# Second block: key tiles padded to 128 rows, moved memsets, own-bank waits for two units

### What does this kernel compute?

```python
def second_block(x, attn_pre_norm, w_in, ...):
    for i in range(DEPTH):                       # DEPTH = 2
        h = rms_norm_2(x, attn_pre_norm[i])      # x: 1 x 512 x 1024
        z = h @ w_in[i]
        aq, ak, av, conv_u, gdn_qkv, gdn_gate, gdn_a, gdn_b = jnp.split(z, offsets, axis=-1)
        y_attn = dilated_attention_mixer(aq, ak, av, positions)   # 4 heads of 64, rotary on q and k
        y_conv = conformer_conv_mixer(conv_u, ...)
        y_gdn = gated_deltanet_mixer(gdn_qkv, gdn_gate, gdn_a, gdn_b, ...)   # 4 heads of 128
        mix = jnp.concatenate([y_attn, y_conv, y_gdn], axis=-1)
        x = x + rms_norm_2(mix @ w_out[i], attn_post_norm[i])
        h = rms_norm_2(x, ffn_pre_norm[i])
        f = (jax.nn.silu(h @ w_gate[i]) * (h @ w_up[i])) @ w_down[i]
        x = x + rms_norm_2(f, ffn_post_norm[i])
```

### What was edited?

The key tiles no longer hold two heads in 64 rows each. Each head gets a tile of 128 rows in which the other head's rows are zero: `keys_exact` (fp32, in the place of `gv`) and `keys_high` (fp32r). The score matmuls then contract over 128 rows with the query tile of both heads. VectorE writes the zeros behind unit 4 (`other_halves`, four memsets of 64x512), does the last step of a key tile's rotation as two operations of 64 rows, and ScalarE rounds each head's tile by itself. The gate rows are contracted over 128 partitions instead of 16, behind one more memset. The layer's other memsets move from ahead of the first `project` to behind unit 7 (`fixed_parts`). In the first layer ScalarE loads its table and makes `rstd` ahead of one of its weight roundings. TensorE waits, ahead of units 4 and 5 and ahead of the wide pairs, for the bank that it writes next only; the wide pairs take their banks in another order at the first input tile.

```diff
@@ -325,6 +325,9 @@
 
 
         with ExitStack() as on:
+            with ExitStack() as padded:
+                sb("before_padded", [P, GH + 2, SEQ], on=padded)
+                padded_keys = sb("padded_keys", [P, 2, SEQ], F32R, on=padded)
             gq, gk, gv = (sb(n, [P, GH, SEQ], on=on) for n in ("gq", "gk", "gv"))
             with ExitStack() as core:
                 kbeg, kout, vb = (sb(n, [P, GH, TB, P], on=core) for n in ("kbeg", "kout", "vb"))
@@ -359,6 +362,8 @@
                     ("a", "ax", "e", "l", "g", "beta", "gc", "egc", "dg", "egl", "beg", "b")}
             expa = sb("expa", [P, GH], on=on)
             eg_last = sb("eg_last", [P, GH, NCH], on=on)
+        keys_high = [qkr2[:, NA, :], qkr2[:, NA + 1, :], padded_keys[:, 0, :], padded_keys[:, 1, :]]
+        keys_exact = gv
         p1, mrs2, msq2 = dm, kb, sqt
         p1c = dm[:, 0, :].rearrange("p (a n) -> p a n", a=2)
         xd, xdT = gk[:, :, 0:TB * HB], gk[:, :, TB * HB:2 * TB * HB]
@@ -698,13 +703,13 @@
         def _(pe):
             pe.sem_inc(unit_done.sem, 2)
 
-            def unit(v, s, kt, rhs_hi, rhs_lo, wait_rhs):
+            def unit(v, s, kt, rhs_hi, rhs_lo, wait_rhs, freed=0):
 
                 def product(k, w, r, start=False, stop=False):
                     return pe.matmul(ps[:, ACC[s], :], w[s][:, k, :], r[:, k, :], start=start, stop=stop)
 
                 pe.wait_ge(w_hi_ready.sem, v * 2 + (s + 1))
-                pe.wait_ge(acc_free.sem, v * 2 + (s + 1))
+                pe.wait_ge(acc_free.sem, v * 2 + (s + 1) - freed)
                 for k in range(kt - 1):
                     wait_rhs(k, s)
                     product(k, whi, rhs_hi, start=k == 0)
@@ -790,11 +795,13 @@
                     slot, pair = (k // 2) % 2, v + k // 4
                     before(k)
                     if k == 0:
-                        pe.wait_ge(acc_free.sem, v * 2 + 2)
+                        pe.wait_ge(acc_free.sem, v * 2 + 1)
                     if k % 2 == 0:
                         pe.wait_ge(w_lo_ready.sem, pair * 2 + (slot + 3))
                     wait_rhs(k, 0)
-                    for o in range(4):
+                    for o in ((0, 2, 3, 1) if k == 0 else range(4)):
+                        if k == 0 and o == 1:
+                            pe.wait_ge(acc_free.sem, v * 2 + 2)
                         bank, w = ps[:, WIDE[o], :], 4 * (k % 2) + columns[o]
                         pe.matmul(bank, whi[slot][:, w, :], h_hi[:, k, :], start=k == 0, stop=False)
                         pe.matmul(bank, whi[slot][:, w, :], h_lo[:, k, :], start=False, stop=False)
@@ -1119,7 +1126,7 @@
 
 
                 def scores(h, b):
-                    t, r = h // 2, 64 * (h % 2)
+                    t = h // 2
                     if h == 0 and b == 0:
                         pe.wait_ge(c2_cast.sem, 5 * 16)
                         pe.wait_ge(qkr2_ready.sem, qkr2_ready.at(L, 2 * NA - 1))
@@ -1127,8 +1134,7 @@
                         pe.wait_ge(S2_used.sem, S2_used.at(L, 2 * h + b - 1))
                     for i in range(2):
                         qb = 2 * b + i
-                        pe.matmul(ps[:, STAT[i], :], qkr2[r:r + 64, t, qb * P:(qb + 1) * P], qkr2[r:r + 64, NA + t, :],
-                                  start=True, stop=False)
+                        pe.matmul(ps[:, STAT[i], :], qkr2[:, t, qb * P:(qb + 1) * P], keys_high[h], start=True, stop=False)
 
                 def scores_masked(b):
                     for i in range(2):
@@ -1139,10 +1145,10 @@
 
                 def scores_turned(h, kt):
 
-                    t, r, n, q0 = h // 2, 64 * (h % 2), h * TB + kt, kt * P
+                    t, n, q0 = h // 2, h * TB + kt, kt * P
                     if n >= 2:
                         pe.wait_ge(E2_ready.sem, E2_ready.at(L, n - 2))
-                    pe.matmul(ps[:, ROT[kt % 2], q0:], za[r:r + 64, NA + t, kt * P:(kt + 1) * P], za[r:r + 64, t, q0:],
+                    pe.matmul(ps[:, ROT[kt % 2], q0:], keys_exact[:, h, kt * P:(kt + 1) * P], za[:, t, q0:],
                               start=True, stop=False)
 
                 def maxima_taken(h, kt):
@@ -1204,12 +1210,11 @@
                         pe.wait_ge(ya_ready.sem, ya_ready.at(L, AH - 1))
                     else:
                         pe.wait_ge(eg_ready.sem, eg_ready.at(L, h - 1))
-                    n = 4 * GH
-                    pe.matmul(ps[:, ROT[0], :], gate_pick[0:n, h:h + 1].to_broadcast([n, P]), gate_rows[0:n, :],
+                    pe.matmul(ps[:, ROT[0], :], gate_pick[:, h:h + 1].to_broadcast([P, P]), gate_rows[:],
                               start=True, stop=True).then_inc(grow_ready.sem, 1)
                     if h >= 1:
                         pe.wait_ge(kb_ready.sem, kb_ready.at(L, h - 1))
-                    pe.matmul(ps[:, ROT[1], :], gate_pick[0:n, GH + h:GH + h + 1].to_broadcast([n, P]), gate_rows[0:n, :],
+                    pe.matmul(ps[:, ROT[1], :], gate_pick[:, GH + h:GH + h + 1].to_broadcast([P, P]), gate_rows[:],
                               start=True, stop=True).then_inc(brow_ready.sem, 1)
                     if h >= 1:
                         pe.wait_ge(turned_used.sem, turned_used.at(L, h - 1))
@@ -1253,7 +1258,7 @@
 
                 for i in range(2, N_IN2):
                     if i >= 4:
-                        unit(V + i // 2, i % 2, KD, h_hi, h_lo, lambda k, s: None)
+                        unit(V + i // 2, i % 2, KD, h_hi, h_lo, lambda k, s: None, 2 if i < 6 else 0)
                     if i == 4:
                         gate_columns()
                     if i == 6:
@@ -1866,8 +1871,11 @@
                 if L == 0:
                     hi_next(V + 1, 0, KD)
                     hi_next(V + 1, 1, KD)
+                    logs_and_exps()
+                    act.wait_ge(stat_ready.sem, stat_ready.at(G, 0))
+                    order.settle()
+                    order.told(rs(rstd[:], ps[:, STAT[0], :], DM), rstd_ready, G, 0)
                     hi_next(V + 2, 0, KD)
-                    norm_rstd(G)
                 NCOL = TB * GH
                 flat = lambda n: cols[n][:].rearrange("p t h -> p (t h)")
 
@@ -1979,7 +1987,12 @@
                     if 0 <= i - 3 < 2 * NA:
 
                         act.wait_ge(rope2_ready.sem, rope2_ready.at(L, i - 3))
-                        order.told(act.activation(qkr2[:, i - 3, :], za[:, i - 3, :], ACT.Copy), qkr2_ready, L, i - 3)
+                        if i - 3 < NA:
+                            order.told(act.activation(qkr2[:, i - 3, :], za[:, i - 3, :], ACT.Copy), qkr2_ready, L, i - 3)
+                        else:
+                            h = 2 * (i - 3 - NA)
+                            order.step(act.activation(keys_high[h], keys_exact[:, h, :], ACT.Copy))
+                            order.told(act.activation(keys_high[h + 1], keys_exact[:, h + 1, :], ACT.Copy), qkr2_ready, L, i - 3)
                     if i == 8:
                         gates()
                     if i == 11:
@@ -2624,15 +2637,24 @@
                         order.step(dve.tensor_tensor(gate_pick[:, n * GH:(n + 1) * GH], of[0], of[1], ALU.add))
                 dve.wait_ge(rstd_ready.sem, rstd_ready.at(G, 0))
 
-                order.step(dve.memset(zp[:, :, 0:GT - 1], 0.0))
-                order.step(dve.memset(ypad[:, :, 0:CT - 1], 0.0))
-                for i in range(NA):
-                    order.step(dve.memset(vaug2[:, 2 * i, :, 64:128], 1.0))
-                    ins = dve.memset(vaug2[:, 2 * i + 1, :, 0:64], 1.0)
-                    if i == NA - 1:
-                        order.told(ins, v2ones_ready, L, 0)
-                    else:
-                        order.step(ins)
+                def fixed_parts():
+
+                    order.step(dve.memset(zp[:, :, 0:GT - 1], 0.0))
+                    order.step(dve.memset(ypad[:, :, 0:CT - 1], 0.0))
+                    order.step(dve.memset(gate_rows[:].bitcast(F32), 0.0))
+                    for i in range(NA):
+                        order.step(dve.memset(vaug2[:, 2 * i, :, 64:128], 1.0))
+                        ins = dve.memset(vaug2[:, 2 * i + 1, :, 0:64], 1.0)
+                        if i == NA - 1:
+                            order.told(ins, v2ones_ready, L, 0)
+                        else:
+                            order.step(ins)
+
+                def other_halves():
+
+                    for h in range(AH):
+                        r = 64 * (h % 2)
+                        order.step(dve.memset(keys_exact[64 - r:128 - r, h, :], 0.0))
 
                 def project(i, dst):
                     if i < 3:
@@ -2702,7 +2724,16 @@
                     order.step(dve.tensor_tensor(tb2[:], z, rope2[:, 0, :], ALU.mult))
                     dve.wait_ge(partner_ready.sem, partner_ready.at(L, 4 * i + 3))
                     order.settle()
-                    order.told(dve.tensor_tensor(z, tb2[:], probs2[:, 2 + i % 2, :], ALU.subtract), rope2_ready, L, i)
+                    if i < NA:
```

(13 more changed lines are left out.)

### What did one profiled run look like?

How to read it: one execution, slowest core, us unless ns; L and a number is a source line. 1 busy time by engine, 2 the same in 40 slices (tenths; PEclk the granted TensorE clock), 3 DMA queues, 4 the chain that set the end, 5 groups by cost and what they waited for, 6 DMA issues and landing times.

```text
span 2531.3 us, 36456 instructions
## 1 busy us (share of the span) xinstructions
PE 2480.5 (98%) x12752; PEld 1976.6 (78%) x12752; DVE 1538.7 (61%) x1998; ACT 1103.5 (44%) x1629; POOL 229.8 (9%) x185
## 2 busy tenths in 40 slices
PE   7999999999999999999999999999999999999998
PEld 6768888887668888887678778888776787788886
DVE  5766755756666746746986554344479865543444
ACT  4655433435654424433485443132334854432323
POOL 1010000000000000004212020000152120200000
PEclk9999999999999999999999999999999999999999
DMA  4203333333113333333220223333222202233333
GB/s 138 75 17 92 92 108 90 93 104 93 59 34 100 96 103 91 100 95 94 59 75 11 67 83 100 90 99 96 79 76 58 76 11 67 83 102 90 99 95 96
DMA packets 384450, 207.99 MB, mean 82 GB/s; under 512 B 9850, under 2 KB 380484, under 8 KB 384340
## 3 DMA queue, kind: packets, MB, share of 16 engines
q1 hardware_dynamic: 381284, 202.79, 27.7%
q0 software_dynamic: 2144, 3.00, 0.5%
q10 hardware_dynamic: 912, 0.77, 0.1%
HBM read 205.27 MB, written 2.10 MB: 82 GB/s over the span
## 4 chain that ended last, share of the span: by engine, by line
PE 86%; DVE 6%; ACT 3%; POOL 2%; issue 2%; DMA 0%; DVEq 0%; SPq 0%; ACTq 0%; POOLq 0%
PE ps L704 63%; PE ps L723 6%; POOL probs L663 2%; PE ps L989 2%; DVE yc L2749 1%; DVE wlo L2300 1%; PE ps L1167 1%; PE ps L1315 1%; ACT whi L1574 1%; PE ps L1049 1%; PE ps L1051 1%; PE ps L1050 1%; PE ps L1145 1%; PE ps L1438 1%; PE ps L1436 1%
## 5 line engine op out<-in xcount | busy, mean ns | idle before, releaser
L1574 ACT ACTIVATE whi<-raw 128x1024 fp32r<-128x1024 f32 (+1 forms) x354 | 395.8, 1118 | 970.1 <-PE ps L704 826.5
L704 PE MATMUL ps<-h_hi,whi 128*128 128x512 f32 x1920 | 760.0, 396 | 2.3 <-DVE za L2643 1.7
L704 PE MATMUL ps<-h_lo,whi 128*128 128x512 f32 x1920 | 748.1, 390 | 0.0
L704 PE MATMUL ps<-h_hi,wlo 128*128 128x512 f32 x1920 | 513.4, 389 | 0.0
L2300 DVE TENSOR_TENSOR wlo<-raw,whi 128x1024 fp32r<-128x1024 f32 (+1 forms) x354 | 466.1, 1318 | 60.8 <-ACT whi L1574 59.8
L704 PEld LDWEIGHTS ps<-h_hi,whi 128*128 128x128 f32 x1920 | 360.6, 188 | 84.0 <-ACT whi L1574 4.4
L704 PEld LDWEIGHTS ps<-h_lo,whi 128*128 128x128 f32 x1920 | 360.7, 188 | 77.8 <-issue 4.3
L704 PEld LDWEIGHTS ps<-h_hi,wlo 128*128 128x128 f32 x1920 | 360.5, 188 | 74.8
L704 PE MATMUL ps<-a_hi,whi 128*128 128x512 f32 x592 | 230.4, 389 | 0.0
L704 PE MATMUL ps<-a_lo,whi 128*128 128x512 f32 x592 | 230.4, 389 | 0.0
L3078 DVE TENSOR_TENSOR cv<-ps,rstd 128x512 f32<-128x512 f32 x80 | 55.3, 692 | 228.6 <-PE ps L704 228.6
(11 more groups left out here) (436 smaller groups left out, 3414.8 us busy)
## 6 DMA issues: line engine op xcount, KB each, us to landing
raw<-in_w_up SPq DMA_DIRECT2D x128, 512.0 KB, 3.8
raw<-in_w_down SPq DMA_DIRECT2D x64, 704.0 KB, 4.6
raw<-in_w_in SPq DMA_DIRECT2D x82, 512.0 KB, 3.8
raw<-in_w_gate SPq DMA_DIRECT2D x40, 512.0 KB, 3.8
raw<-in_w_o SPq DMA_DIRECT2D x16, 512.0 KB, 3.7
raw<-in_w_out SPq DMA_DIRECT2D x16, 512.0 KB, 3.7
xs<-in_x SPq DMA_DIRECT2D x2, 1024.0 KB, 6.6
raw<-in_w_gate SPq DMA_DIRECT2D x8, 256.0 KB, 2.8
```

What stands on the lines that cost most here:

```text
L704: return pe.matmul(ps[:, ACC[s], :], w[s][:, k, :], r[:, k, :], start=start, stop=stop)
L1574: act.activation(whi[s][:, 0:kt, :], raw[s][:, 0:kt, :], ACT.Copy).then_inc(w_hi_ready.sem, 1)
```

### How long did it take before?

| what | before |
|---|---|
| time, median of 3 runs | 2534.21 us (2533.85 to 2534.29) |
| span of the profiled execution | 2531.3 us |
| TensorE busy | 2480.5 us (98%) |
| VectorE busy | 1538.7 us (61%) |
| ScalarE busy | 1103.5 us (44%) |
| GpSimd busy | 229.8 us (9%) |
| mean granted TensorE clock | 1.000 |
| chain that ended last | TensorE 86%, VectorE 6%, ScalarE 3%, GpSimd 2% |

### Did it help?

Run time stayed within half a per cent, up by 0.23%.

| what | before | after |
|---|---|---|
| time, median of 13 runs each | 2534.21 us (2533.00 to 2534.74) | 2539.66 us (2539.03 to 2541.61) |
| ratio to before, 95% interval | | 1.0023 [1.0016, 1.0031] |
| span of the profiled execution | 2531.3 us | 2537.8 us |
| mean granted TensorE clock | 1.000 | 0.997 |
| TensorE busy | 2480.5 us | 2477.7 us |

The changed kernel is slower by 5.45 us in the medians, 0.23%.

A forecast was written before the change was run, and what follows sets the result against it. The prediction took TensorE, 98% busy, to bound the kernel. Later first scores (plus 6 us) minus TensorE savings (4.5 us) gave about plus 1.5 us: 2535.7 us, between 2528.0 and 2541.0 us 8 times in 10.

The forecast's parts named there:

- The first layer's 1.3 us wait ahead of unit 4 goes: First layer, TensorE's 1.3 us idle for VectorE's scaling: moved memsets, earlier rstd and own-bank wait should take it away.
- the scores start about 3 us later in each layer: First scores of each layer: more VectorE and ScalarE work ahead, gain at unit 4 counted in; plus 6 us.
- not 1.9: VectorE ahead of the first scores: four more memsets, by the row of 0.48 us about 1.9 us.
- twice 1.6: VectorE ahead of the scores: half-tile subtractions cost as much as whole ones, 1.6 us while GpSimd is at work.
- Full-height matmuls save 4 to 5 us: Score steps save 0.1 to 0.6 us at most of them, gate heads about 0.3; 2 to 2.5 us per layer.
- side by side at three steps: Three steps per layer where two heads overlap; padded keys run one behind the other, giving back about 0.35 us each.
- The gate heads: Gate matmuls in each layer: about 0.3 us saved at each gate head.
- Plus 6 minus 4.5, no change that matters: Whole kernel: later scores against TensorE savings, about plus 1.5 us, 2535.7 us; within 0.2% given 0.66.
- VectorE's slack could take up the memsets: Strongest way to the other side: scores start no later, TensorE's saving stays whole with the 1.3 us; 2528.5 us.

### Why the prediction missed the clock and held the range

**Main cause.** The padding of the key tiles puts more work of VectorE and ScalarE ahead of the first attention scores: four memsets, halved subtractions, separate roundings. TensorE, which bounds the kernel, waits for them 4.7 us in each layer where it waited 0.3, and in this wait its granted clock falls from 1.00 to 0.50 (2.4 to 1.2 GHz). With the key tiles put back alone the kernel took 2531.58 us; padded, 2539.66. The wait and the clock are two prices: with TensorE kept busy by 18 useless matmuls inside the wait, the scores started at the same time, the clock stayed at 1.00, and the kernel took 2535.61 us. So the fall of the clock costs 4.05 us in the two layers by the medians; between the first and the second scores alone the two traces differ by 4.85 us.

The ledger, in medians of the runs:

| part | us | how it is worked out |
|---|---|---|
| other parts of the change (own-bank waits, moved memsets, earlier `rstd`, gate rows) | -2.45 | keys put back: 2531.58 against 2534.03 before, on the same chip; the interval just touches no change |
| score matmuls over full height | -3.25 | 2539.66 after against 2542.91 with 64 rows |
| fall of the clock | +4.05 | 2539.66 after against 2535.61 kept busy |
| longer wait ahead of the first scores | +7.3 | by the waits in the traces 2 x (4.7 - 1.07) = 7.3; the same is left of 2542.91 - 2531.58 = 11.33 without the clock |
| sum | +5.65 | measured +5.45 |

The rows are differences between the same few runs, so their sum comes out near the measured time by itself. What checks them is the last part: read from the waits, it is what the runs leave for it.

**Point by point.**

- *The first layer's 1.3 us wait ahead of unit 4 goes.* Right, and a wait of 0.8 us ahead of the wide pairs, the first matmuls of the layer's input projection, went with it, which the prediction had not seen.
- *But TensorE then only comes sooner to the first scores, whose feeders are already late; the scores start about 3 us later in each layer, 6 us in all.* Right in the sum. They start 2.1 us later in the first layer (1181.72 to 1183.84 us) and 3.7 us in the second (1877.28 to 1883.68 us, 6.4 later, of which 2.7 came over from the first layer): 5.8 us. Part of that is luck. The memsets took 2.6 us and not 1.9, since they stood 0.65 us apart; the first two half subtractions took 2.31 us and not twice 1.6, as GpSimd ended at 1178.22 us, before they did (1179.48). The two errors nearly cancel.
- *Full-height matmuls save 4 to 5 us, although the two heads no longer run side by side at three steps.* About right in all, with the parts mis-sized. The scores save 3.25 us, where the forecast had some 2. The gate heads, put at 0.3 us each or 2.4 us in all, give about 0.8: from a layer's first gate matmul to its last 30.12 us before and 29.71 after (30.13 and 29.71 in the second layer). At the last two heads of the first layer the step is 0.33 us shorter; at the first two nothing is saved, and TensorE waits longer for other engines there (1.11 instead of 1.02 us and 0.7 instead of 0.5). That makes some 4.1 us. Side by side was real: with 64 rows the score matmul starts 0.02 us after the other head's, and such a step lasts 1.70 us against 1.97 us. The Trainium skill, "TensorEngine Tiling (Array Packing)", Key Properties, says the same of the array's tiles: "Different tiles can execute LdWeights and Matmul in parallel". The trace agrees, by those 0.27 us.
- *Plus 6 minus 4.5, no change that matters.* This step failed. It took a wait at its face value and let TensorE go on at full speed behind it. With the fall of the clock, 4.05 us, and the parts as measured, the sum is 5.8 - 4.1 + 4.05 = 5.75 us; measured is 5.45. The forecast of 2535.7 us fell 4 us short. The range (2528.0 to 2541.0) held the time near its upper end, by its width and not because the clock had been thought of. The change is slower by 0.23%, just beyond the 0.2% that the prediction called no change; it had given that a chance of 0.15.
- *VectorE's slack could take up the memsets.* It was not enough. VectorE's wait of 1.19 us for GpSimd ahead of the last subtraction went, but with the memsets moved to where VectorE waits anyway TensorE's wait fell from 4.7 to 2.9 us and the kernel took 2535.53 us, so they had cost 1.8 us of each wait. What was left came from the halved subtractions and the second rounding: with whole key tiles the wait was 1.07 us.

The Trainium skill, "TensorE: Matmul & The Clock Gate", Part 1, has it that "the default state is throttled, and activity releases the throttle". The trace agrees that an idle engine loses its clock: the granted clock was 1.00, then 0.56 within the wait, then 0.50 for the first 5 us of work behind it. By that rule a forecast would have added to the wait the time at half speed, which is the term that was left out.

How the remaining 2.9 us would have to be taken away, so that the clock stays up without useless work, was not tried.

### What carries over to other kernels?

When a change puts work of another engine ahead of something that the bounding TensorE waits for, forecast the new length of that wait, and if it grows to some us ask what the clock will do behind it; here about half of the wait's growth (4.05 of 7.3 us) came on top. A matmul saved per step is worth little if its operands take longer to make: the full height saved 3.25 us, the zeros and halves that it needed cost 11.3 us, the clock's share among it. If such a wait cannot be avoided, matmuls that nobody reads, placed inside it, can be cheaper than idling.

### What was not expected of the hardware?

- The granted clock fell to 0.50 in the one long wait of each layer, although TensorE is 98% busy over the span. With a wait of 2.94 us it fell too, there not in the wait but 0.4 to 1.1 us after work had begun again (worked out from the granted clock by stretch in the two layers), and stayed low for about 3.4 us. Waits of 1.3 us (before, ahead of unit 4) and 1.07 us (keys put back) left it at 1.00, and the 512-column matmuls behind them start 0.23 us apart.
- At half clock the unit's matmuls last 0.63 us instead of 0.39, and start 0.43 us apart instead of 0.23 (1186.99 and 1187.41 us; the 18 useless ones took 4.24 us, the last of them 0.39).
- Memsets of 64x512 take 0.48 us each, the same as one of 128x512, and stood 0.65 us apart where four followed each other in the key tiles; no run shows why they did not follow closer.
- A subtraction of two 64-row halves costs twice one of 128 rows: 3.28 us while GpSimd works, 1.41 us when it is done, against 1.59 and 0.69 us for the whole tile.
- The mean of the granted clock over a span is no measure for such falls. At the start of the kernel before, from 18.60 to 20.31 us, the 512-column matmuls start 0.43 us apart, as at half clock, while the granted clock is listed as 1.00 there; in the kernel with the useless matmuls the same stretch is listed as 0.50. So that kernel has a mean of 0.997, like the kernel after, although its clock stayed up in both waits. The readings above go by the stretches and by the matmuls' own times.
